# A causal mask applied by GpSimd on probabilities instead of by TensorE on scores

## The edit

The mask matmul (identity times a tile of -30000 above the diagonal, accumulated on the scores) is gone. Behind the exponential of a group with a diagonal block, GpSimd sets the masked 128x128 part of the probabilities to zero in place, and the value matmul of that group waits for it. GpSimd's loads of weights are put in the order of the same plan, between these selects.

```diff
@@ tensor_score
             t = te.matmul(ST[s][:, j, 0:n], lhsT=key_block(G, blk)[0:rows, :], rhs=QX[G.head][0:rows, G.M * 512 + off:(G.M + 1) * 512],
-                          start=True, stop=(not diag))
-            if diag:
-                t = te.matmul(ST[s][:, j, 0:128], lhsT=ident_bf[:, :], rhs=maskneg[:, :], start=False, stop=True)
+                          start=True, stop=True)
@@ tensor_value
         qt.wait_ge(exp_done, G.n)
+        if G.blocks[-1][3]:
+            qt.wait_ge(masked, G.n)
@@ pool_attention
+        for what, it in plan:
+            if what == "score" and it.blocks[-1][3]:
+                pool_mask(it)
+            elif what == "score":
+                continue
+            elif what == "proj":
+                pool_next_weights(it)
+
+    def pool_mask(G):
+
+        j = len(G.blocks) - 1
+        diag = PT[G.n % 3][:, j, 0:128]
+        qg.wait_ge(exp_done, G.n)
+        ge.affine_select(out=diag, in_=diag, pattern=[[1, 128]], compare_op=ALU.is_ge, fill=0.0, base=0, channel_multiplier=-1).then_inc(*masked.up(G.n))
+
+    def pool_next_weights(p):
+
+        if p.uses[-1][0] != proj_end[p.kind, p.mla, p.pair]:
+            return
+        if p.mla:
+            if p.kind == "z":
+                if p.pair < 7:
+                    pool_weights(0, G_ZM, True, p.pair + 1, proj_end["z", True, p.pair])
+                else:
+                    pool_weights(0, G_ZF, False, 0, proj_end["z", True, 7])
+                if p.pair < 6:
+                    pool_latent_weights(p.pair + 2)
...
+        elif p.pair < 7:
+            slot, first = {"k": (1, G_FK), "v": (2, G_FV), "q": (3, G_FQ), "z": (0, G_ZF)}[p.kind]
+            pool_weights(slot, first, False, p.pair + 1, proj_end[p.kind, False, p.pair])
```

More of the change, by code:

```diff
@@ L26 @@
 CW3 = float(TWO_PI - CW1 - CW2)
-NEG_BIG = -30000.0
 Group = namedtuple("Group", "n mla pair head M blocks width off first last slot_o")
@@ L226, in build_program @@
     ident_f = sb("ident_f", [128, 128], F32)
-    maskneg = sb("maskneg", [128, 128], BF16)
     tri_f = sb("tri_f", [128, 128], F32)
@@ L326, in build_program @@
     exp_done = signal("exp_done")
+    masked = signal("masked")
     dve_done = signal("dve_done")
@@ L921, in pool_consts @@
         triangle(ident_f, 1.0, 1, ALU.is_equal, -1, "ident_f")
-        triangle(maskneg, NEG_BIG, -1, ALU.is_gt, 1, "maskneg")
         triangle(tri_f, 1.0, 1, ALU.is_ge, -1, "tri_f")
@@ L964, in pool_attention @@
         pool_latent_weights(1)
+        pool_weights(3, G_FQ, False, 0)
         for event in (lt_reader(NB - 1), lt_reader(NB - 2)):
@@ L973, in pool_attention @@
         ge.memset(TQsrc, 1.0).then_inc(*pool_done.up("tkones"))
[L974 to L983, removed]
-                else:
-                    pool_weights(slot, first, False, 0, *([proj_end["z", True, 7]] if slot == 0 else []))
+        for what, it in plan:
[17 more added lines that the diff above has]
+                    pool_weights(0, G_ZM, True, p.pair + 1, proj_end["z", True, p.pair])
+                else:
+                    pool_weights(0, G_ZF, False, 0, proj_end["z", True, 7])
+                if p.pair < 6:
+                    pool_latent_weights(p.pair + 2)
+                elif p.pair == 6:
+                    pool_weights(1, G_FK, False, 0, *[proj_end[x, True, 6] for x in "kvq"])
+                else:
+                    pool_weights(2, G_FV, False, 0, *[proj_end[x, True, 7] for x in "kvq"])
+        elif p.pair < 7:
+            slot, first = {"k": (1, G_FK), "v": (2, G_FV), "q": (3, G_FQ), "z": (0, G_ZF)}[p.kind]
+            pool_weights(slot, first, False, p.pair + 1, proj_end[p.kind, False, p.pair])
     def pool_branch(which):
@@ L1113, in build_program @@
     signals = [consts_made, consts_in, wl_in, wms_in, wms_ready, tk_saved, wo_in, gpost_in, pe_done, scores_done, values_done, proj_done,
-               act_done, exp_done, dve_done, pool_done] + x_in + kpe_in + wbig_in + bias_in + chw_in + xr_in + out_done
+               act_done, exp_done, masked, dve_done, pool_done] + x_in + kpe_in + wbig_in + bias_in + chw_in + xr_in + out_done
     return nc, es, {s.name: s.value for s in signals}
```

## The program it belongs to

```python
s = jnp.einsum('bhqd,bhkd->bhqk', qb, k, preferred_element_type=jnp.float32) * scale
if cq is not None:
    s = s + (cq[..., :, None] - cum[:, :, None, :])
s = jnp.where(key_pos[None, :] <= qpos[:, None], s, -jnp.inf)
p = jax.nn.softmax(s, axis=-1)
return jnp.einsum('bhqk,bhkd->bhqd', p.astype(v.dtype), v)
```

## Baseline

| what | value |
|---|---|
| median of 3 runs | 2407.81 us |
| profiled execution | 2406.13 us, span 2405.1 us |
| TensorE matmuls busy | 2016.6 us (84%) |
| ScalarE busy | 1344.0 us (56%) |
| VectorE busy | 1262.0 us (52%) |
| GpSimd busy | 210.2 us (9%) |
| mask matmuls (512) busy | 114.0 us |
| granted TensorE clock | 0.958 |

### Profiler output for the unedited kernel

One profiled execution on the slowest core, in us unless ns is written; L12 is line 12 of the kernel. 1 busy time (PEld: TensorE's weight loads), 2 busy tenths in 40 slices (PEclk: granted clock), 3 DMA queues, 4 the chain that ended last, 5 costly groups with the idle time before them and its releaser, 6 DMA issues.

```text
span 2405.1 us, 34895 instructions; the slowest of 8 cores (2397.9 to 2405.1 us)
## 1 busy us (share of the span) xinstructions
PE 2016.6 (84%) x11821; PEld 975.2 (41%) x11821; DVE 1262.0 (52%) x1745; ACT 1344.0 (56%) x1848; POOL 210.2 (9%) x313
## 2 busy tenths in 40 slices
PE   2666788787888888799999999999999998969964
PEld 1332333333333333345454545454545453424421
DVE  4776566666575766646464646464646463211212
ACT  1663567675866768575757575757575656111111
POOL 1541000000000000000000000000000000003334
PEclk9987899999999999999999999999999999989989
DMA  3331000000000000000101000000000001242135
GB/s 97 124 105 22 8 14 9 1 9 1 9 1 8 9 1 9 1 14 3 18 4 17 7 15 6 16 6 15 6 15 10 11 1 18 37 76 47 27 105 158
DMA packets 26732, 63.76 MB, mean 27 GB/s; under 512 B 3584, under 2 KB 8000, under 8 KB 26496
## 3 DMA queue, kind: packets, MB, share of 16 engines
q0 software_dynamic: 14896, 23.43, 6.4%
q1 hardware_dynamic: 11664, 38.09, 5.2%
HBM read 74.65 MB, written 9.19 MB: 35 GB/s over the span
## 4 chain that ended last, share of the span: by engine, by line
PE 60%; DVE 18%; ACT 11%; issue 7%; DMA 1%; POOL 1%; DVEq 0%; ACTq 0%; SPq 0%; POOLq 0%
PE ST L491 16%; PE OP L508 12%; ACT ARENA L651 10%; DVE RT L815 8%; PE PJ L441 5%; DVE ARENA L681 5%; PE PJ L465 4%; PE PJ L459 4%; PE ST L570 3%; PE ST L555 2%; PE ST L557 2%; PE PJ L557 2%; PE OP L555 2%; PE PJ L470 2%; DVE TMP L817 2%
## 5 line engine op out<-in xcount | busy, mean ns | idle before, releaser
L651 ACT ACTIVATE ARENA<-ST 128x1024 bf16<-128x1024 f32 (+3 forms) x1408 | 1156.0, 868 | 476.7 <-PE ST L491 291.0
L491 PE MATMUL ST<-ARENA 128*128 128x512 bf16 (+7 forms) x2112 | 574.7, 347 | 53.3 <-ACT ARENA L651 39.0
L508 PE MATMUL OP<-ARENA 128*128 128x512 bf16 (+3 forms) x2112 | 573.9, 347 | 0.1
L681 DVE CAST ARENA<-PJ 64x512 bf16<-64x512 f32 (+3 forms) x608 | 330.4, 565 | 394.5 <-PE PJ L459 178.7
L815 DVE RECIPROCAL RT<-OP 64x512 f32<-64x512 f32 x128 | 429.5, 3355 | 75.9 <-PE OP L508 73.4
L491 PEld LDWEIGHTS ST<-ARENA 128*128 128x128 bf16 (+1 forms) x2112 | 171.8, 98 | 349.4 <-issue 263.0
L508 PEld LDWEIGHTS OP<-ARENA 128*128 128x128 bf16 x2112 | 193.8, 98 | 185.5 <-issue 5.8
L441 PE MATMUL PJ<-uT,WBIG 128*128 128x512 bf16 x512 | 136.6, 415 | 54.7 <-DVE ARENA L681 54.6
L948 POOL DMA_DIRECT2D WBIG<-w_grp x40 | 21.6, 540 | 1617.8 <-PE PJ L441 736.9
L465 PE MATMUL PJ<-WBIG,uT 128*128 128x128 bf16 x2112 | 132.1, 221 | 14.8 <-DVE ARENA L681 14.8
L465 PEld LDWEIGHTS PJ<-WBIG,uT 128*128 128x128 bf16 x2112 | 125.2, 99 | 29.2 <-issue 17.6
(11 more groups left out here) (150 smaller groups left out, 1814.2 us busy)
## 6 DMA issues: line engine op xcount, KB each, us to landing
OGAf<-xl SPq DMA_DIRECT2D x37, 512.0 KB, 4.5
WBIG<-w_grp POOLq DMA_DIRECT2D x48, 256.0 KB, 3.6
out<-ARENA SPq DMA_DIRECT2D x16, 512.0 KB, 3.7
ARENA<-xl SPq DMA_DIRECT2D x12, 512.0 KB, 3.6
WBIG<-w_bra POOLq DMA_DIRECT2D x8, 256.0 KB, 4.3
OGAf<-w_out POOLq DMA_DIRECT2D x2, 1024.0 KB, 18.4
TKreg<-w_brf POOLq DMA_DIRECT2D x8, 256.0 KB, 4.2
TKreg<-w_grp POOLq DMA_DIRECT2D x8, 256.0 KB, 4.8
```

What stands on the lines that cost most here:

```text
L491: t = te.matmul(ST[s][:, j, 0:n], lhsT=key_block(G, blk)[0:rows, :], rhs=QX[G.head][0:rows, G.M * 512 + off:(G.M + 1) * 512], start=True, ...
L508: t = te.matmul(OP[G.slot_o][:, off:512], lhsT=value_block(G, blk), rhs=PT[G.n % 3][:, j, 0:n], start=(G.first and j == 0), stop=(G.last a ...
L651: ae.activation(out=PT[it.n % 3][:, 0:ng, 0:it.width], in_=ST[it.n % 2][:, 0:ng, 0:it.width], func=AF.Exp, scale=float(MLA_SCALE if it.mla ...
L681: ve.tensor_copy(out=out, in_=in_).then_inc(*dve_done.up(*event))
```

## Measured

New time over old: 1.0175, so slower.

The changed kernel takes 2451.25 us (median of 4 runs, 2445.95 to 2455.56) against 2408.72 us (4 runs): 1.0175 times as long, 95% interval 1.0152 to 1.0199, some 43 us slower.

What follows compares the result with a forecast made beforehand. It took TensorE as mostly setting the attention's pace, with 60% of the chain. 20 us saved, less 8 to 12 us lost in part, gave a net gain of about 13 us: 2395 us, range 2377 to 2413 us.

Steps and rivals of the forecast that it cites:

- the term of 4 us: GpSimd's six waits for MLA weight tiles, now between selects: about 1 us each or less, some 4 us lost at most.
- a held queue: Slower side: late GpSimd starts or this delay four value matmuls at 128 ends 0.1 us, MLA saving nil: 2420 us; slower 0.15.
- The gain of 20 us: Attention: 512 mask matmuls removed, about 31 us of TensorE's stream; with its 60% of the chain and earlier exponentials, 20 us saved.
- 0.45 us from exponential to value matmul: Diagonal groups: a 0.29 us select plus a handoff more, estimated 0.45 us, against 0.44 us available with a projection between.
- 8 us: Stretch ends without a projection: value matmul comes about 0.15 us earlier and waits; perhaps half of 128 pay, some 8 us.

## Looking back

### Why the prediction was wrong

The forecast was 2395 us, a net gain of 13 us; measured were 2451.25 us, a loss of 43 us.

**The main cause is GpSimd's in-order queue.** Six times in the MLA half GpSimd issues a pair's weight loads, waits for their landing and negates a part of the tile; the change put the selects of the causal mask into the same queue behind it. At one such place 5.5 us passed from the release of the loads to the first select (634.86 to 640.33), while the first probabilities to be masked were ready after 2.5 us, and TensorE stood still for 2.6 us. With the wait and the negation alone moved to a place where the tile has long landed, the kernel took 2432.1 us: 19 of the 43 us. The Trainium skill ("DMA: Bandwidth & Descriptors", "Rules for kernel authors") advises to issue a DMA early and wait on its semaphore late; this run agrees, by those 19 us.

**The step that failed on this:** the prediction saw these six waits, and allowed "about 1 us each or less, some 4 us at most", since three groups of scores lie between the gate projection and the next diagonal one. These groups do give 2.2 to 2.8 us, and the 3.6 us of waiting less those are its 1 us. But it did not count the three issues ahead of the wait (some 0.55 us each) nor the negation behind it (0.36 us). So the first select came 2.7 to 3.3 us late at each of the six places of one core, and the term of 4 us measured 19. It had even named "a held queue" as the way to the slower side, but as 0.1 us at every diagonal value matmul. As worded, 512 such waits are 51 us, which with at most 15 us saved in the FoX half gives some 2444 us and not the 2420 it states; that 2444 lies near the measured time is luck, since the queue was held six times for 3 us.

**The gain of 20 us was not there.** The prediction priced a mask matmul at 0.06 us of TensorE's stream, 31 us for 512, and took 60% of it by TensorE's share of the chain, although it said that the saving vanishes in the MLA half, where half of the masks are. A kernel without any mask, neither matmul nor select, with the start of before, took 2415.6 and 2413.3 us, no less than the 2408 to 2413 us of before. In steady stretches (a stretch is 512 queries of one head) the saving was real but small, 0.06 to 0.17 us for each stretch with its four masks: 5.5 us over the three later query stretches of all FoX pairs, 2.1 us over the last two of the MLA pairs. Four times 0.06 us of stream would be 0.24 us; at the FoX stretch end looked at, the last exponential started 0.17 us earlier. Against this stood stretches in which TensorE's clock fell to 1.2 GHz: in the first head's first stretch of the FoX pairs the changed kernel lost 5.4 us, the kernel without any mask 4.0 us, and with the mask matmuls put back beside the selects that loss was gone (2.9 us under before). So the share of the chain, which says where time was spent, was read as the share of the stream that could be saved.

**The selects' own cost had the right mechanism and was too small.** The prediction allowed 0.45 us from exponential to value matmul, called that just enough where a projection stands between them, and so let half of 128 stretch ends be late, for 8 us. Seen at one end, with a projection, were about 0.56 us (1575.62 to 1576.18), and the value matmul was late there too. In the steady stretches named above the selects cost 13 us, nearly twice what the mask matmuls had cost there. In the total, taking out the selects gave 11 us (2425.3 to about 2414.4 us, with the held queue and the start mended) and 7.7 us (2432.1 to 2424.4 us, with the late start); in both cases the MLA stretches M=1, second head, got longer, by 2.3 and 6.6 us, and took a part back.

**Not foreseen at all: some 5 us at the start.** Without the mask tile to make, GpSimd issues the 864 KB load of latent weights 0.57 us earlier, and VectorE's first instruction, which waits for a small constant, starts some 7 us later (17.1 instead of 10.5 us, medians of the cores). That the large load holds up the small one is read from their order and was not tried by itself. Making the tile again brought the first exponential from 213.0 back to 208.5 us. What this is worth in the total is less sure: three pairs of kernels that differ by the tile alone gained 1.0, 6.8 and 10.0 us (2451.25 to 2450.3, 2432.1 to 2425.3, and 2424.4 to 2414.4 us without any mask).

Together, by place and in medians of the cores, the changed kernel lost about 18 us at the held queue; 5.6 us in the steady stretches without the hold, where the selects cost more than the mask matmuls did; 5.1 us in the first query stretch of the FoX pairs, with the low clock; 5.3 us at the start; 2.9 us in the MLA stretches M=1, second head; and 1.3 us behind the attention. That is about 38 of the 39 us between the two profiled executions. What stays open is the clock in those MLA stretches: they took 2.9 to 9.6 us more than before in every other kernel, with and without the mask matmul.

### What to carry to other kernels

Before work moves onto an idle engine, read that engine's queue in program order: an engine that is 9% busy could still be held for 5.5 us by three issues, a wait of 3.5 us for a DMA and a small instruction behind it, and whatever stands behind them inherits that. A saved matmul is worth only what the next engine in the chain can use, so price it at the place, by how much earlier the following exponential or copy could start, and not by its slot times the engine's share of the chain. And here 0.6 us in the issue of a big load went with some 7 us in the start of an engine that waited for a small one.

### What the runs showed of the hardware

The granted clock can fall because work is left out. Where TensorE had done 33 instead of 39 matmuls in the 6 us ahead, the next 32 matmuls ran almost wholly at 1.2 GHz and took 3.45 instead of 1.95 us. Over the eight stretches of that kind (first query stretch, first head, of each FoX pair) the low clock was granted for 6.5 us before and for 2.0 us with mask matmuls and selects together, but for 16 to 18 us in the six kernels without the mask matmuls, whether they had the selects or not. The kernel before had it in two of the eight pairs, so the mask matmuls did not rule it out either.

Of the 512 selects on a core, six took 0.62 to 0.82 us instead of 0.29 us. All six started 0.02 to 0.23 us after VectorE had started to multiply two tiles from SBUF, and ended 0.15 us after that multiplication; one of them:

```profile
1245.93 0.69 DVE L821 TENSOR_TENSOR OGBf<-TMP,ARENA 64x512 bf16<-64x512 f32 x1
1245.96 0.82 POOL L986 TENSOR_SCALAR_AFFINE_SELECT ARENA<-ARENA 128x128 bf16<-128x128 bf16 x1 [1.50 <-ACT ARENA L650]
```

The Trainium skill ("GPSIMD Engine Reference", "8. Key points") names contention between the two engines for VectorE instructions with two SBUF inputs; the trace agrees at those places, but six times 0.5 us is no part of the cause.
